# Waiting for weight chunks by halves, and for the low part of transposed rows at the product that reads it

**Profiler page.** One profiled execution on the slowest core, in us unless ns is written; L12 is line 12 of the kernel. 1 busy time (PEld: TensorE's weight loads), 2 busy tenths in 40 slices (PEclk: granted clock), 3 DMA queues, 4 the chain that ended last, 5 costly groups with the idle time before them and its releaser, 6 DMA issues.

```text
span 408.9 us, 5845 instructions; the slowest of 8 cores (407.3 to 408.9 us)
## 1 busy us (share of the span) xinstructions
PE 398.7 (98%) x2291; PEld 331.9 (81%) x2291; DVE 317.7 (78%) x453; ACT 267.9 (66%) x358; POOL 3.0 (1%) x7
## 2 busy tenths in 40 slices
PE   8899999999999999999999999999999999999994
PEld 5788888987777777777799898999988788888873
DVE  2698867469987847799863889875389999998895
ACT  3683714267556494977792857886568787778772
POOL 0020000000000000000000000000000000000000
PEclk9999999999999999999999999999999999999999
DMA  7979640069993936876699999998649999999931
GB/s 174 326 265 325 198 123 0 2 180 319 335 327 115 262 123 198 200 208 205 208 262 324 330 321 289 326 275 293 197 156 277 303 324 346 335 337 345 336 131 51
DMA packets 17051, 98.64 MB, mean 241 GB/s; under 512 B 2304, under 2 KB 3584, under 8 KB 6144
## 3 DMA queue, kind: packets, MB, share of 16 engines
q1 hardware_dynamic: 16592, 97.55, 75.8%
q10 hardware_dynamic: 432, 0.73, 0.7%
HBM read 97.74 MB, written 0.52 MB: 240 GB/s over the span
## 4 chain that ended last, share of the span: by engine, by line
PE 81%; DVE 9%; DMA 6%; ACT 2%; issue 1%; SPq 0%; DVEq 0%; ACTq 0%
PE bank L1181 22%; PE bank L1183 21%; PE bank L1182 21%; DVE w_lo L737 6%; DMA raw<-in_weights 6%; PE bank L1169 5%; PE bank L1461 2%; PE bank L1463 2%; PE bank L1462 2%; PE bank L1387 1%; PE bank L1561 1%; PE bank L1541 1%; ACT w_hi L379 1%; PE bank L1414 1%; PE bank L1326 1%
## 5 line engine op out<-in xcount | busy, mean ns | idle before, releaser
L737 DVE TENSOR_TENSOR w_lo<-raw,w_hi 128x1024 fp32r<-128x1024 f32 x168 | 197.0, 1221 | 39.8 <-ACT w_hi L379 38.7
L379 ACT ACTIVATE w_hi<-raw 128x1024 fp32r<-128x1024 f32 x168 | 168.0, 1054 | 36.6 <-PE bank L1183 19.9
L1181 PE MATMUL bank<-w_hi,own_hi 128*128 128x512 f32 x208 | 83.7, 402 | 0.4 <-DVE hid L1104 0.3
L1183 PE MATMUL bank<-w_hi,own_lo 128*128 128x512 f32 x208 | 81.3, 391 | 0.0
L1182 PE MATMUL bank<-w_lo,own_hi 128*128 128x512 f32 x208 | 81.1, 390 | 0.0
L1181 PEld LDWEIGHTS bank<-w_hi,own_hi 128*128 128x128 f32 x208 | 39.1, 188 | 10.0 <-issue 1.2
L1183 PEld LDWEIGHTS bank<-w_hi,own_lo 128*128 128x128 f32 x208 | 39.0, 188 | 8.5
L1182 PEld LDWEIGHTS bank<-w_lo,own_hi 128*128 128x128 f32 x208 | 39.2, 188 | 7.2
L1181 PE MATMUL bank<-w_hi,act_hi 128*128 128x512 f32 (+1 forms) x120 | 43.4, 362 | 1.1 <-DVE w_lo L729 1.1
L1183 PE MATMUL bank<-w_hi,act_lo 128*128 128x512 f32 (+1 forms) x120 | 42.5, 354 | 0.0
L1182 PE MATMUL bank<-w_lo,act_hi 128*128 128x512 f32 (+1 forms) x120 | 42.4, 354 | 0.0
(11 more groups left out here) (196 smaller groups left out, 588.6 us busy)
## 6 DMA issues: line engine op xcount, KB each, us to landing
raw<-in_weights SPq DMA_DIRECT2D x84, 1024.0 KB, 9.6
x_feat<-in_x_turned SPq DMA_DIRECT2D x8, 320.0 KB, 11.1
gates<-in_gate_bias SPq DMA_DIRECT2D x1, 1024.0 KB, 10.6
raw<-in_weights SPq DMA_DIRECT2D x1, 768.0 KB, 9.8
past_raw<-in_x_turned SPq DMA_DIRECT2D x1, 512.0 KB, 14.3
gain<-in_g_mem SPq DMA_DIRECT2D x1, 512.0 KB, 10.4
gain<-in_g_cross SPq DMA_DIRECT2D x1, 512.0 KB, 12.1
mem_tile<-in_mem SPq DMA_DIRECT2D x1, 512.0 KB, 12.1
```

The costliest lines, as they stand in the source:

```text
L379: act.activation(w_hi_t[c % W_RING][:, cols], raw[RAW_SLOT[c]][:, cols], ACT.Copy).then_inc(w_hi, 1)
L737: dve.tensor_tensor(w_lo_t[c % W_RING][:, cols], raw[RAW_SLOT[c]][:, cols], w_hi_t[c % W_RING][:, cols].bitcast(F32), ALU.subtract).then_i ...
L1181: pe.matmul(dst, hi, whi, start=first, stop=False)
L1183: return pe.matmul(dst, lo, whi, start=False, stop=last)
```

**Starting point.**

- measured runs: 410.15 us median
- profiled execution: 410.68 us, span of its slowest core 408.9 us (cores 407.3 to 408.9)
- TensorE matmul (PE) busy: 398.7 us, 98%
- TensorE weight load (PEld) busy: 331.9 us, 81%
- VectorE (DVE) busy: 317.7 us, 78%
- ScalarE (ACT) busy: 267.9 us, 66%
- granted TensorE clock: 0.999 on the slowest core
- chain that ended last: PE 81%, DVE 9%, DMA 6%, ACT 2%, issue 1%
- split of the weights, low part (L737): 168 pieces of 1221 ns
- split of the weights, high part (L379): 168 pieces of 1054 ns
- weight transfers: 84 of 1024 KB, 9.6 us to landing

**Reference program.**

```python
h = rmsnorm(x, g_mix)
qa, ka, va, qb, kb, vb, gpre = split(h @ w_in)                 # w_in 1024 x 7424
A = dilated_attention(rope(qa), rope(ka), va)                  # 3 groups of 8 heads
B = banded_attention(rope(qb), rope(kb), vb, 128, sink)        # 8 query heads, 2 kv heads
ga, gb = sigmoid(gpre + b_gate)
x += (ga * (A @ w_branch_a) + gb * (B @ w_branch_b)) @ w_out
q = rmsnorm(x, g_cross) @ w_cq;  k, v = split(rmsnorm(mem, g_mem) @ w_ckv)
x += cross_attention(q, k, v) @ w_co                           # 4 heads, 256 memory tokens
x += relu(rmsnorm(x, g_mlp) @ w_1) ** 2 @ w_2                  # 4096 hidden
out = rmsnorm(x, g_final)
```

**Modification.** The wait for a chunk is no longer made once for both halves, but in front of products 0 and 2 of each panel of four, each for the half that holds their weights (in the key/value chunk of eight narrow products, in front of products 0 and 4). Where TensorE reads rows that were just transposed, the wait for their low part moves from the start of the panel to the third matmul of its first product, which is the first to read the low part; the same holds for the hidden rows of the MLP and for the output of cross attention, whose high part has a semaphore of its own. The wait for the low part of the dilated attention's output moves from the first branch chunk to the second, which is the first to read it. No instruction of the other engines, no transfer, no matmul and no order is changed.

```diff
@@ -1172,23 +1172,31 @@
             def chunk_ready(c):
                 pe.wait_ge(w_lo_v, 2 * (c + 1))
 
+            def chunk_half_ready(c, half):
+                pe.wait_ge(w_lo_v, 2 * c + 1 + half)
+
             def rows(c, k, width=NCOL):
                 cols = slice(k * width, (k + 1) * width)
                 return w_hi_t[c % W_RING][:, cols], w_lo_t[c % W_RING][:, cols]
 
-            def product(dst, hi, lo, whi, wlo, first, last):
+            def product(dst, hi, lo, whi, wlo, first, last, low_ready=None):
 
                 pe.matmul(dst, hi, whi, start=first, stop=False)
                 pe.matmul(dst, hi, wlo, start=False, stop=False)
+                if low_ready is not None:
+                    pe.wait_ge(*low_ready)
                 return pe.matmul(dst, lo, whi, start=False, stop=last)
 
-            def half_panel(c, dst, hi, lo, part, between=None, at=2):
+            def half_panel(c, dst, hi, lo, part, between=None, at=2, low_ready=None):
 
                 for k in range(4):
                     kk = 4 * part + k
                     if k == at and between is not None:
                         between()
-                    ins = product(dst, hi[:, kk, :], lo[:, kk, :], *rows(c, k), part == 0 and k == 0, part == 1 and k == 3)
+                    if k % 2 == 0:
+                        chunk_half_ready(c, k // 2)
+                    ins = product(dst, hi[:, kk, :], lo[:, kk, :], *rows(c, k), part == 0 and k == 0, part == 1 and k == 3,
+                                  low_ready if k == 0 else None)
                 return ins
 
             def near(t):
@@ -1248,7 +1256,6 @@
 
 
             for part in range(2):
-                chunk_ready(K1 + part)
                 for t in range(NEAR):
                     if part == 0:
                         pe.wait_ge(v_out, t + 1)
@@ -1261,12 +1268,13 @@
                     ins.then_inc(w_used, 1)
 
 
-            chunk_ready(KVS)
             for t in range(NEAR):
 
                 pe.wait_ge(rope_mul, ROPE[f"k1_{t}"] + 1)
                 hi, lo = near(t)
                 for k in range(KD):
+                    if k % 4 == 0:
+                        chunk_half_ready(KVS, k // 4)
                     ins = product(bank[t][:, 0:WIN], hi[:, k, :], lo[:, k, :], *rows(KVS, k, WIN), k == 0, k == KD - 1)
                 ins.then_inc(acc_done if t < NEAR - 1 else w_used, 1)
                 if t < 2:
@@ -1274,7 +1282,6 @@
 
 
             def own_chunk(c, dst, part):
-                chunk_ready(c)
                 half_panel(c, dst, own_hi, own_lo, part).then_inc(w_used, 1)
 
             def rotated(name, turn_no):
@@ -1481,26 +1487,29 @@
             mem_keys(2)
 
 
-            def split_ready(name):
+            def high_ready(name):
                 pe.wait_ge(tr_act, TURN[name] + 1)
-                pe.wait_ge(tr_lo, LOWS[name])
+
+            def low_of(name):
+                return tr_lo, LOWS[name]
 
             pe.wait_ge(bt_lo_out, 1)
-            pe.wait_ge(at_lo_out, 1)
             pe.wait_ge(gate_read, 4)
             pe.wait_ge(dmax, 16)
             for n in range(4):
 
                 which = 1 - n % 2
                 hi, lo = ((at_hi, at_lo), (bt_hi, bt_lo))[which]
-                chunk_ready(BRANCH + n)
+                if n == 1:
+                    pe.wait_ge(at_lo_out, 1)
                 for k in range(4):
+                    if k % 2 == 0:
+                        chunk_half_ready(BRANCH + n, k // 2)
                     ins = product(bank[n // 2 * 2 + which][:, :], hi[:, k, :], lo[:, k, :], *rows(BRANCH + n, k), k == 0, k == 3)
                 ins.then_inc(w_used, 1)
 
-            def split_chunk(c, dst, src, part, between=None, at=2):
-                chunk_ready(c)
-                half_panel(c, dst, *src, part, between, at).then_inc(w_used, 1)
+            def split_chunk(c, dst, src, part, between=None, at=2, low_ready=None):
+                half_panel(c, dst, *src, part, between, at, low_ready).then_inc(w_used, 1)
 
             own = (own_hi, own_lo)
 
@@ -1510,19 +1519,19 @@
 
             merged_turn(0)
             mem_keys(3)
-            split_ready("mg0")
-            split_chunk(W_OUT, bank[0][:, :], own, 0, lambda: merged_turn(1), at=1)
-            split_ready("mg1")
-            split_chunk(W_OUT + 1, bank[0][:, :], own, 1)
+            high_ready("mg0")
+            split_chunk(W_OUT, bank[0][:, :], own, 0, lambda: merged_turn(1), at=1, low_ready=low_of("mg0"))
+            high_ready("mg1")
+            split_chunk(W_OUT + 1, bank[0][:, :], own, 1, low_ready=low_of("mg1"))
             split_chunk(W_OUT + 2, bank[1][:, :], own, 0)
             norm_turn("nc0", xn[0], 0, XN_CROSS[0])
             split_chunk(W_OUT + 3, bank[1][:, :], own, 1)
             mem_values(0)
             norm_turn("nc1", xn[0], 1, XN_CROSS[1])
-            split_ready("nc0")
-            split_chunk(W_CQ, bank[2][:, :], own, 0)
-            split_ready("nc1")
-            split_chunk(W_CQ + 1, bank[2][:, :], own, 1)
+            high_ready("nc0")
+            split_chunk(W_CQ, bank[2][:, :], own, 0, low_ready=low_of("nc0"))
+            high_ready("nc1")
+            split_chunk(W_CQ + 1, bank[2][:, :], own, 1, low_ready=low_of("nc1"))
             split_chunk(W_CQ + 2, bank[3][:, :], own, 0)
 
             def query_turn(b):
@@ -1568,10 +1577,10 @@
             mem_values(3)
             cross_weighted(2)
             cross_weighted(3)
-            pe.wait_ge(xo_lo, 1)
-            split_chunk(W_CO, bank[0][:, :], own, 0)
-            pe.wait_ge(xo_lo, 2)
-            split_chunk(W_CO + 1, bank[0][:, :], own, 1)
+            pe.wait_ge(xo_hi, 1)
+            split_chunk(W_CO, bank[0][:, :], own, 0, low_ready=(xo_lo, 1))
+            pe.wait_ge(xo_hi, 2)
+            split_chunk(W_CO + 1, bank[0][:, :], own, 1, low_ready=(xo_lo, 2))
             split_chunk(W_CO + 2, bank[1][:, :], own, 0)
             norm_turn("nm0", xn[1], 0, XN_MLP[0])
             split_chunk(W_CO + 3, bank[1][:, :], own, 1)
@@ -1582,25 +1591,29 @@
 
                     pe.wait_ge(hid_done, i - 1)
                 elif i == 0:
-                    split_ready(f"nm{part}")
-                split_chunk(w1_chunk(i, part), bank[(4, 7)[i % 2]][:, :], own, part, beside, at)
+                    high_ready(f"nm{part}")
+                split_chunk(w1_chunk(i, part), bank[(4, 7)[i % 2]][:, :], own, part, beside, at,
+                            low_of(f"nm{part}") if i == 0 else None)
 
             def mlp_turn(i):
                 pe.wait_ge(hid_done, i + 1)
                 transposes(f"h{i}", [hid[:, i % 2, n * P:n * P + P] for n in range(4)])
 
             def mlp_second(i):
-                split_ready(f"h{i}")
+                high_ready(f"h{i}")
                 for half in range(2):
                     c = w2_chunk(i) + half
-                    chunk_ready(c)
 
                     last = i == FB - 1
                     for n, (b, cols) in enumerate((MLP_OUT_LAST if last else MLP_OUT)[half]):
                         for k in range(4):
                             whi, wlo = (w[:, cols] for w in rows(c, k))
+                            if n == 0 and k % 2 == 0:
+                                chunk_half_ready(c, k // 2)
                             ins = product(bank[b][:, 0:cols.stop - cols.start], hT_hi[:, i % 2, k, :], hT_lo[:, i % 2, k, :],
-                                          whi, wlo, k == 0 and (i == 0 or last and half == 1), k == 3 and (last or i == FB - 2 and half == 1))
+                                          whi, wlo, k == 0 and (i == 0 or last and half == 1),
+                                          k == 3 and (last or i == FB - 2 and half == 1),
+                                          low_of(f"h{i}") if half == 0 and k == 0 else None)
                         if i == FB - 1 and half and n == 0:
                             ins.then_inc(acc_done, 1)
                     ins.then_inc(w_used, 1)
```

**Effect.** About level: a run takes 0.27% less time than it did.

| | before | after |
|---|---|---|
| median of the measured runs | 410.32 us | 409.04 us |
| ratio of the times | | 0.9973, 95% interval 0.9963 to 0.9984 |
| profiled execution, its slowest core's span | 410.68 us, 408.9 us | 409.09 us, 407.3 us |
| busy PE, PEld, DVE, ACT | 398.7, 331.9, 317.7, 267.9 us | 397.2, 332.2, 317.2, 267.3 us |

A forecast was written before the change was run, and what follows sets the result against it. TensorE was taken to bound the kernel nearly everywhere; 410.15 us less 0.3 to 1.3 us from its waits, likeliest 0.7, gave 409.4 us, between 408.2 and 410.9, with 0.96 for a time within 2%.

The forecast's parts named there:

- TensorE dense, so only its stalls can be won: Nearly the whole kernel: TensorE busy 398.7 of 408.9 us, so only its waits of 0.9 us and 0.4 us can be won.
- Both waits for a chunk's second half go: Weight loads waiting for w_lo in two places: 0.9 us together may go, one perhaps only in part.
- Nearly all of the 0.39 us in front of the output projection of cross attention (w_co) goes: W_CO stage, load idle behind own_lo: the new order removes nearly all 0.39 us, the high part being out before.
- Part comes back: VectorE and ScalarE get nothing less to do, so part of the saving returns as waits for hid or xn; no separate size.
- Satisfied waits cost nothing: About 115 more TensorE waits, two per panel of four products, nearly all already satisfied: no cost that can be seen.
- its rival: Satisfied waits inside a panel or product delay the load behind: 115 times 0.11 us, 12.7 us, so 422.8 us; over 2% slower: 0.03.

**Why the prediction was right, and where its terms were not.**

**The main cause, outright.** TensorE bounds this kernel (98% busy), and the change takes away four short stalls of it, part of which comes back as others. By the distances between matmuls (medians over the cores), those for a chunk's second half, near 101 and 107 us, gave 0.94 us, of which 0.67 us came back as a new wait near 128 us; those for low parts, near 300 and 324 us, gave 0.57 us, with 0.10 us back near 320 us. The sum is 0.74 us; the times gave 1.1 us (ratio 0.9973, 0.9963 to 0.9984, that is 0.7 to 1.5 us), and where the rest of it lies is not shown. With only the waits by halves the kernel was 0.4 us faster than before, with only the later low waits 0.5 us.

**TensorE dense, so only its stalls can be won: held.** The prediction took from the waits of the weight loads 0.9 us for w_lo (the low halves of the weights) in two places and 0.4 us for own_lo (the low part of the transposed rows) in one, took off a part that comes back, and forecast 0.7 us of gain, 409.4 us. The time came to 409.04 us, 1.1 us of gain. The forecast is within half a microsecond, but partly by luck: three of its terms were off and cancelled, as told below.

**Both waits for a chunk's second half go: held, and the size too.** The distances gave 0.94 us against 0.9 us in the idle of the loads. The reason given was that a VectorE piece of 1.22 us stands between the halves; six matmuls of the first half at 0.23 us cover 1.4 us, and no stall came back at the second half. The prediction thought one of the two might go only in part; both went whole (0.45 and 0.55 us became 0.03 us).

**Nearly all of the 0.39 us in front of the output projection of cross attention (w_co) goes: too large.** The wait went, but only 0.22 us was won by it. A weight load stood idle for 0.39 us, while the matmuls lost 0.22 us there: two distances of 0.34 us became 0.23. In the stream of 512-column products the idle of a load was thus larger than what the matmuls lost. At 101 and 107 us, behind transposes whose matmuls start only 0.11 us apart, the two agreed (0.41 and 0.51 us of idle, 0.42 and 0.52 us lost).

**A stall was missed, and so stood in the sum at nothing.** In front of the first product with the hidden rows of the MLP a load stood idle for 0.51 us, labelled "issue" and thus not counted. The load began 0.07 us behind the end of the VectorE instruction that makes the low part of these rows (hT_lo). The change took 0.35 us there, more than at w_co. With only the low waits moved this stall was gone; with only the halves it stayed, at 0.49 us.

**Part comes back: held; the place was wrong.** The prediction expected part of the gain to come back as waits for hid (the MLP's hidden rows, which VectorE finishes) or xn (the normalized rows). At hid 0.10 us came back; the main part, 0.67 us of the 0.94, came back near 128 us at ScalarE's copy of the transposed keys, k2T. The reason is the one that was given, engines that get nothing less to do: between 100 and 128 us TensorE gained 1.00 us and ScalarE's copy 0.36 us. When the copy was moved 1 us forward in ScalarE's order, TensorE lost 0.91 us at the copy of the next keys, k3T, 15 us later, and the time was no better (0.9985 of the kernel before, against 0.9973). Between its upper end of 1.3 us and its likeliest gain of 0.7 us the prediction left 0.6 us for this; 0.77 us came back, 0.17 us more. The wait at w_co gave 0.17 us less than forecast, and the missed stall gave 0.35 us more. So the forecast of 0.7 us meets the 0.74 us of the distances because these errors cancel, which is luck.

**Satisfied waits cost nothing: held.** The prediction put the added waits at nothing; its rival was 0.11 us for each of 115 of them, 422.8 us. By the trace's records they are somewhat more, 119 more weight loads with a wait and 13 more wait instructions. With 1524 more satisfied waits, one in front of each matmul of the products, the kernel took 409.21 us (0.9987 of the kernel before) and the matmuls stayed 0.23 us apart. Only 161 wait instructions were added by that; each of the 1524 weight loads carried a wait, against 217 without them. The Trainium skill, "Perfetto Trace Analysis", section "Identifying Dependency Chains", says that instructions which wait on several engines may get semaphore instructions in front of them for the additional conditions; the trace agrees as far as it goes: most of the added waits stand on the weight loads themselves and few in instructions of their own, though it does not show why these few.

**The label "issue".** The Trainium skill, "Perfetto Trace Analysis", section "Optimization Strategy", advises to go to the gaps of the most-contended engine and to find for each the semaphore that ends it, in the source too. That points at the missed stall here: 0.51 us of idle with no releaser named, and in the source a wait for the low part at that place.

**What to carry to other kernels.**

On an engine that is 98% busy, a later or finer wait is worth the few stalls that the trace shows in front of it, tenths of a microsecond each. Satisfied waits of TensorE cost nothing that 1524 of them could show, so such waits may be as fine as the producer's pieces. Size each gain by the distances between matmuls, not by the idle of the loads, and look up in the source every gap labelled "issue" that ends just behind another engine's record. Compare places and not names: the same idle of 0.33 us stood under "issue" before the change and under w_lo after it, and nothing had moved. Then ask, from the chain of waits, whether the stretch behind the gain belongs to another engine: here 0.67 of the 0.94 us that the halves gave were lost 20 us later, and shifting one copy only shifted the loss.

**What had not been expected of the hardware.**

A stall that the records give as 0.39 us of idle of a weight load cost the matmuls 0.22 us, spread over two distances of 0.34 us instead of 0.23: the first matmul behind the stall has a record of 0.50 us and the pace is back only with the third. And 1524 more satisfied waits of TensorE left no trace in its pace (0.22 to 0.23 us from matmul to matmul), though each of the 1524 weight loads carried a wait and 161 more wait instructions stood between them.
